# Modulation weights issued by GpSimd's queue instead of SyncE's, in a two-layer encoder trunk

## The chip, the cores and the metric

The kernel runs on one core of a Trainium2 chip. The metric is the device time of one execution in microseconds (us), and the median of three runs is 2218.4 us. TensorE (PE), VectorE (DVE), ScalarE (ACT), GpSimd (POOL) and SyncE (SP) each work through their own instructions in order and wait for each other by semaphores. A DMA is issued by one engine's queue and moves its data on the core's 16 DMA engines.

## What is computed

The input x has 256 positions of 2048 features and passes two layers. Each layer normalises x, scales and shifts it by a modulation, mixes positions (layer 0 by means over windows, layer 1 by the HGRN recurrence), adds the gated result, and does the same again with a SwiGLU feed-forward part. The modulation is what the change is about: per layer, one vector of 2048 values times a matrix of 2048 x 12288, cut into six parts.

```python
cond = jax.nn.silu(c)
for layer in range(DEPTH):
    mod = cond @ w_ada[layer] + b_ada[layer]
    sh_m, sc_m, g_m, sh_f, sc_f, g_f = jnp.split(mod[:, None, :], N_MOD, axis=-1)
    h = rms_norm(x, norm_mix_gain[layer]) * (1.0 + sc_m) + sh_m
    ...
    x = x + g_m * y
    h = rms_norm(x, norm_ffn_gain[layer]) * (1.0 + sc_f) + sh_f
    x = x + g_f * swiglu(h, w_ffn_in[layer], w_ffn_out[layer])
```

All is float32. The matrices w_ada come in 384 loads of 512 KB, beside 696 loads of that size for all other weights.

## The kernel before

**Main products.** Every large product is done in steps of one 128-row tile of weights (128 x 512) against both blocks of 128 positions. ScalarE rounds a pair of tiles to its high part (w_hi, L905), VectorE takes the difference to the low part (w_lo, L1230), and TensorE forms hi x hi, lo x hi and hi x lo: six matmuls a step (L589 to L591). SP loads the pairs (`load_w`, L369 to L375) into four slots of `raw`; a slot is free when its low part has been taken. `w_hi` and `w_lo` have four slots each too. `START`, `A0`, `OUT0`, `H0`, `C_H` and the like are step or chunk numbers: the first feed-forward product of layer 0 begins at step `A0`, HGRN's at `H0` (chunk `C_H`).

**Modulation.** The 24 units of the modulation are 1024 columns each, and each takes 16 loads of 128 rows by 1024 columns. The first seven units are the head (`HEAD`, L109): nothing can start without them. Their loads use a ring of 16 slots, of which 0 to 3 lie in `ada` and 4 to 15 in `ada_head`. TensorE multiplies the first 6 to 9 loads of a head unit (`multiply_loads`, L609 to L619), VectorE folds the others into an accumulator (`fold`, L1257 to L1292; L1276 for a unit's first fold, L1279 for the rest), and TensorE sums that over its partitions (L624). Unit 6 is the last: 9 loads are multiplied and loads 9 to 15 folded. The other 17 units (`BEHIND`, L111) use only the four slots of `ada`. VectorE folds them one at a time between the low parts of weights, at steps written down by hand: `due` (L37) spreads the 16 folds of a unit over the steps of its span (`SPAN`, L121). Which slot a load takes, and how often that slot was used before, is told by `ada_slot` (L155): load n takes the slot of load n - 4, and waits until that has been folded (L392).

**Who issues the loads.** SP issues everything in one order. In the head it issues unit after unit with the pool layer's weights between them (L421 to L441). After it, `load_chunk` (L406 to L414) goes through the same steps as VectorE: the pair of the step, then the modulation loads that are due at the step:

```python
            def load_chunk(src, at, first, n, loaded=0):
                for s in range(n):
                    if s % 2 == 0 and s >= loaded:
                        k = first + s
                        load_w(src[k * P:(k + 2) * P, at:at + CH])
                    for span in SPAN.values():
                        for _ in due(t.get("step"), KD, *span):
                            load_ada()
                    t.tick("step")
```

Because `load_w` waits for a slot of `raw`, SP runs four pairs ahead of VectorE, and so do the modulation loads. A unit's load 4 also brings its two bias rows of 2 KB (L382 to L389), which wait for the unit that used them before. GpSimd makes constants at the start (L493 to L520) and, when the last product before HGRN is done, those of HGRN (L522 to L537). It issues no DMA.

Of the kernel before, what the change touches and what calls it, by code (L numbers as in the profile page):

```python
# [13 lines left out]
P = 128  # L14
CH = 512
# [25 lines left out]
def build(nc, x, c, norm_mix_gain, norm_ffn_gain, w_ada, b_ada, pool_w, pool_scale, hgrn_w_in,  # L41
          hgrn_w_out, hgrn_norm_gain, hgrn_lb, w_ffn_in, w_ffn_out, final_gain, out):
    D = x.shape[2]
# [87 lines left out]
    def in_columns(u):  # L131

        return u < len(HEAD) and not is_gate(u)
# [30 lines left out]
    with ctx:  # L164
# [3 lines left out]
        def sem(name):  # L168
            return ctx.enter_context(nc.semaphore(name))
# [88 lines left out]

        raw_loaded = [sem(f"raw_loaded{i}") for i in range(RAW)]
        ada_loaded = [sem(f"ada_loaded{i}") for i in range(ADA_HEAD)]  # L260
        ada_free = [sem(f"ada_free{i}") for i in range(ADA_HEAD)]
        params_loaded = sem("params_loaded")
        x_loaded = sem("x_loaded")
# [83 lines left out]

        def ada_arrived(eng, n):
            slot, before = ada_slot(n)
            eng.wait_ge(ada_loaded[slot], 16 * (before + 1))  # L350

        def ada_used(eng, n):
            slot, before = ada_slot(n)
# [5 lines left out]
        def buffer_uses(u):  # L359

            return u - 1 if u < len(HEAD) else u

        block = ctx.enter_context(nc.Block())

        @block.sync
        def _(sp):
# [7 lines left out]
                sp.dma_start(raw[:, slot], src.rearrange("(a p) n -> p a n", p=P)).then_inc(raw_loaded[slot], 16)  # L374
                t.tick("raw")  # L375

            def load_ada():
                u, k = t.get("ada") // KD, t.get("ada") % KD
                layer, section, half = UNITS[u]
                mixed = section == MIX_F  # L380
                at = SH_F * D + half * CH if mixed else section * D + half * UW
                if k == ADA and not in_columns(u):  # L382
                    n = rows_before(u)
                    if n > 1:
                        sp.wait_ge(unit_summed, 2 * (n - 1))
                    for r in range(2):
                        row = 64 * (n % 2) + 32 * r
                        col = at + r * (D if mixed else CH)
                        sp.dma_start(bias[row:row + 1, :], b_ada[layer:layer + 1, col:col + CH]).then_inc(bias_loaded[n % 2], 16)  # L389
                slot, before = ada_slot(t.get("ada"))  # L390
                if before:
                    sp.wait_ge(ada_free[slot], before)  # L392
                block = w_ada[layer, k * P:(k + 1) * P]
                if mixed:
                    block = block[:, SH_F * D:(SC_F + 1) * D].rearrange("p (a d) -> p a d", a=2)[:, :, half * CH:(half + 1) * CH]
                    into = ada_buffer(slot).rearrange("p (a n) -> p a n", a=2)
                    sp.dma_start(into, block).then_inc(ada_loaded[slot], 16)  # L397
                else:
                    sp.dma_start(ada_buffer(slot), block[:, at:at + UW]).then_inc(ada_loaded[slot], 16)  # L399
                t.tick("ada")  # L400

            def load_unit(first=0, last=KD):
                for _ in range(first, last):
                    load_ada()

            def load_chunk(src, at, first, n, loaded=0):  # L406
                for s in range(n):
                    if s % 2 == 0 and s >= loaded:
                        k = first + s
                        load_w(src[k * P:(k + 2) * P, at:at + CH])  # L410
                    for span in SPAN.values():
                        for _ in due(t.get("step"), KD, *span):
                            load_ada()
                    t.tick("step")  # L414

            at = 0
            for src in (c, norm_mix_gain, norm_ffn_gain, hgrn_norm_gain, hgrn_lb):
# [50 lines left out]
            load_ffn_in(1)  # L468
            for n in range(NCH):
                if n == NCH - 1:  # L470
                    assert t.get("ada") == KD * len(UNITS)
                    for slot in range(2):
                        ada_used(sp, t.get("ada") - ADA + slot)
                    sp.dma_start(fgain, final_gain.rearrange("(a n) -> a n", a=1).to_broadcast([P, D])).then_inc(fgain_loaded, 16)
                load_chunk(w_ffn_out[1], n * CH, 0, KF)
            last = D - CH
# [15 lines left out]
        def _(pool):  # L492
# [25 lines left out]
            for _, w, m, cols_of in pieces:  # L518
                pool.affine_select(out=m, in_=m, compare_op=ALU.is_ge, fill=0.0, base=w - 1,
                                   pattern=[[-1, cols_of]], channel_multiplier=1).then_inc(band_begun, 1)  # L520

            multiplied(pool, C_H - 1)  # L522
            pool.memset(keep[:, :], 1.0).then_inc(hgrn_consts, 1)
            pool.memset(masks[:, :, :], 1.0).then_inc(hgrn_consts, 1)
# [9 lines left out]
            for j, h in enumerate(LEVELS):  # L534
                m = masks[:, j, :].rearrange("p (b o) -> p b o", o=h)
                pool.affine_select(out=m, in_=m, compare_op=ALU.is_ge, fill=0.0, base=h - 1,
                                   pattern=[[2 * h, P // (2 * h)], [0, h]], channel_multiplier=-1).then_inc(hgrn_consts, 1)  # L537

        @block.tensor
        def _(pe):  # L540
# [682 lines left out]
        def _(dve):  # L1223
# [33 lines left out]
            def fold():  # L1257
                u = t.get("unit")
                first, last = folded(u)
                k = first + t.get("folds")  # L1260
                n = u * KD + k
                slot, _ = ada_slot(n)
                a = unit_buffer(u)
                if k == first and u > 0 and turned(u - 1):
                    dve.wait_ge(parts_ready, turned_before(u))
                elif k == first and buffer_uses(u) > 0:
                    dve.wait_ge(unit_reduced, buffer_uses(u))
                ada_arrived(dve, n)
                if in_columns(u) and k == last - 1:
                    ada_used(dve, n - 1)  # L1270
                    ada_used(dve, u * KD + first - 1)
                    row = a[0:1, :].rearrange("p (a n) -> p a n", a=2)
                    dve.tensor_tensor(row, row, modp[0:1, :, :], ALU.add).then_inc(row_added, 1)
                    dve.wait_ge(row_added, columns_before(u) + 1)
                if k == first:
                    ins = dve.tensor_scalar(a, ada_buffer(slot), cond[:, k:k + 1], None, ALU.mult)  # L1276
                else:
                    ada_used(dve, n - 1)
                    ins = dve.scalar_tensor_tensor(a, ada_buffer(slot), cond[:, k:k + 1], a, ALU.mult, ALU.add)  # L1279
                ins.then_inc(ada_free[slot], 1)  # L1280
                t.tick("folds")
                if k == last - 1:
                    if not in_columns(u):
                        ada_used(dve, n)
                        at = rows_before(u)
                        dve.wait_ge(bias_loaded[at % 2], 32 * (at // 2 + 1))
                        for r in range(2):
                            row = 64 * (at % 2) + 32 * r
                            b = a[row:row + 1, r * CH:(r + 1) * CH]
                            dve.tensor_tensor(b, b, bias[row:row + 1, :], ALU.add).then_inc(unit_summed, 1)  # L1290
                    t.tick("unit")
                    t.n["folds"] = 0  # L1292
# [562 lines left out]
```

## Time and profile before

| | |
|---|---|
| runs | 2217.2, 2218.4, 2220.11 us (median 2218.4) |
| profiled execution | 2218.21 us, of which the span is 2216.5 us |
| TensorE busy | 2164.0 us, 98% |
| VectorE busy | 1663.0 us, 75% |
| ScalarE busy | 998.9 us, 45% |
| GpSimd busy | 17.9 us, 1% |
| DMA | 574.38 MB, mean 259 GB/s |

The span runs from the first to the last instruction of one profiled execution, and every position in time below is counted from its start. Busy time counts an engine's work, not its waits. In the rows, `out<-in` are the program's names of the tiles, `xN` is a count of instructions, and `SPq` is the DMA queue of SP. PEclk is the clock granted to TensorE, 1.00 being the full 2.4 GHz.

### The profile page before, as it was taken

How to read it: one execution, taken by the hardware profiler on the slowest of the kernel's cores; microseconds unless marked ns; L12 is line 12 of the kernel's file. 1: busy time of each engine (PE TensorE's matmuls, PEld its weight loads, DVE VectorE, ACT ScalarE, POOL GpSimd, SP SyncE). 2: the span in 40 equal slices, each digit the busy share in tenths (PEclk: the TensorE clock that was granted, in tenths of full speed). 3: DMA queues.
4: the chain of work that ended last, by engine and by line, in shares of the span. 5: the costliest groups of instructions: out<-in, count | busy, mean ns of one | idle time of the engine just before them, and what ended most of it. 6: DMA issues, size and time to landing. Idle time of an engine off the chain costs nothing.

```text
span 2216.5 us, 25207 instructions
## 1 busy us (share of the span) xinstructions
PE 2164.0 (98%) x9785; PEld 1758.4 (79%) x9785; DVE 1663.0 (75%) x1713; ACT 998.9 (45%) x1116; POOL 17.9 (1%) x77
## 2 busy tenths in 40 slices
PE   7999999999999999999999999999999999999998
PEld 3557887888888888788888888878888888888886
DVE  5778899999988876578787888677755678456644
ACT  3224544444444443464645455544454444444343
POOL 1000000000000000100000000000000000000000
PEclk9999999999999999999999999999999999999999
DMA  9999998999898986476656664568866687658764
GB/s 374 406 399 343 337 335 307 317 324 318 308 346 307 330 295 238 143 240 205 210 171 208 200 199 135 180 245 304 299 184 191 189 262 260 181 190 290 242 213 139
DMA packets 250356, 574.38 MB, mean 259 GB/s; under 512 B 17558, under 2 KB 17750, under 8 KB 249724
## 3 DMA queue, kind: packets, MB, share of 16 engines
q1 hardware_dynamic: 250236, 572.77, 75.7%
q8 instruction: 77, 1.26, 0.2%
q14 instruction: 43, 0.35, 0.0%
HBM read 570.60 MB, written 2.10 MB: 258 GB/s over the span
## 4 chain that ended last, share of the span: by engine, by line
PE 89%; DVE 4%; SPq 2%; DMA 2%; issue 2%; ACT 0%; DVEq 0%; ACTq 0%
PE prod L589 27%; PE prod L591 27%; PE prod L590 27%; DVE acc L1279 2%; PE small L832 2%; DMA ada_head<-in_w_ada 2%; PE small L660 1%; SPq L399 1%; PE modp L617 1%; SPq L397 1%; DMA pscale<-in_pool_scale 1%; PE modp L624 0%; PE small L806 0%; PE modp L651 0%; SPq L374 0%
## 5 line engine op out<-in xcount | busy, mean ns | idle before, releaser
L905 ACT ACTIVATE w_hi<-raw 128x1024 fp32r<-128x1024 f32 x696 | 736.3, 1061 | 1026.6 <-PE prod L591 937.9
L1230 DVE TENSOR_TENSOR w_lo<-raw,w_hi 128x1024 fp32r<-128x1024 f32 x696 | 847.7, 1222 | 430.1 <-ACT w_hi L905 428.5
L589 PE MATMUL prod<-w_hi,h_hi 128*128 128x512 f32 x2072 | 820.9, 396 | 4.9 <-issue 1.9
L591 PE MATMUL prod<-w_hi,h_lo 128*128 128x512 f32 x2072 | 809.2, 391 | 0.0
L590 PE MATMUL prod<-w_lo,h_hi 128*128 128x512 f32 x2072 | 808.1, 390 | 0.0
L589 PEld LDWEIGHTS prod<-w_hi,h_hi 128*128 128x128 f32 x2072 | 390.6, 189 | 87.0 <-issue 3.4
L591 PEld LDWEIGHTS prod<-w_hi,h_lo 128*128 128x128 f32 x2072 | 389.9, 188 | 82.4
L590 PEld LDWEIGHTS prod<-w_lo,h_hi 128*128 128x128 f32 x2072 | 390.8, 189 | 79.6 <-issue 1.4
L1279 DVE SCALAR_TENSOR_TENSOR acc<-ada,cond,acc 128x1024 f32<-128x1024 f32 x255 | 325.9, 1278 | 0.4
L589 PE MATMUL prod<-w_hi,g_hi 128*128 128x512 f32 x688 | 268.9, 391 | 0.0
L591 PE MATMUL prod<-w_hi,g_lo 128*128 128x512 f32 x688 | 267.7, 389 | 0.0
L590 PE MATMUL prod<-w_lo,g_hi 128*128 128x512 f32 x688 | 267.7, 389 | 0.0
L590 PEld LDWEIGHTS prod<-w_lo,g_hi 128*128 128x128 f32 x688 | 129.2, 188 | 27.2 <-issue 0.5
L589 PEld LDWEIGHTS prod<-w_hi,g_hi 128*128 128x128 f32 x688 | 129.2, 188 | 27.1 <-issue 0.5
L591 PEld LDWEIGHTS prod<-w_hi,g_lo 128*128 128x128 f32 x688 | 129.2, 188 | 26.9
L617 PE MATMUL modp<-ada,cond_rows 128*128 128x512 f32 x112 | 57.1, 669 | 11.6 <-DMA brows<-in_b_ada 7.0
L617 PEld LDWEIGHTS modp<-ada,cond_rows 128*128 128x128 f32 x112 | 23.6, 216 | 41.7 <-issue 38.8
L832 PEld LDWEIGHTS small<-qdec,kdec 128*128 128x128 f32 x448 | 54.3, 191 | 2.2
L832 PE MATMUL small<-qdec,kdec 128*128 128x64 f32 x448 | 53.0, 271 | 0.0
L660 PE MATMUL small<-ident,tok 128*128 128x128 f32 x272 | 38.0, 286 | 9.8 <-issue 7.9
L660 PEld LDWEIGHTS small<-ident,tok 128*128 128x128 f32 x272 | 33.5, 147 | 15.6 <-issue 9.2
L617 PE MATMUL modp<-ada_head,cond_rows 128*128 128x512 f32 x96 | 42.3, 592 | 0.0
(182 smaller groups left out, 1088.4 us busy)
## 6 DMA issues: line engine op xcount, KB each, us to landing
raw<-in_w_ffn_in SPq DMA_DIRECT2D x352, 512.0 KB, 4.7
ada<-in_w_ada SPq DMA_DIRECT2D x300, 512.0 KB, 6.2
raw<-in_w_ffn_out SPq DMA_DIRECT2D x176, 512.0 KB, 4.5
raw<-in_hgrn_w_in SPq DMA_DIRECT2D x128, 512.0 KB, 3.9
ada_head<-in_w_ada SPq DMA_DIRECT2D x84, 512.0 KB, 15.0
raw<-in_hgrn_w_out SPq DMA_DIRECT2D x32, 512.0 KB, 3.7
raw<-in_pool_w SPq DMA_DIRECT2D x8, 512.0 KB, 15.7
xs<-in_x SPq DMA_DIRECT2D x2, 1024.0 KB, 17.1
```

What stands on the lines that cost most here:

```text
L397: sp.dma_start(into, block).then_inc(ada_loaded[slot], 16)
L399: sp.dma_start(ada_buffer(slot), block[:, at:at + UW]).then_inc(ada_loaded[slot], 16)
L589: pe.matmul(o, hi[:, k, ts], wh, start=(begin and s == 0), stop=False)
L590: pe.matmul(o, hi[:, k, ts], wl, start=False, stop=False)
L591: mm = pe.matmul(o, lo[:, k, ts], wh, start=False, stop=(end and s == n - 1))
L617: mm = pe.matmul(modp[:, o], cond_rows[:, k], ada_buffer(slot)[:, o * CH:(o + 1) * CH], start=(k == 0), stop=(in_columns(u) and k == n_row ...
L660: mm = pe.transpose(small[half][:, o:o + P], block_of(tb, 2 * half + j), ident[:, :])
L832: mm = pe.matmul(small[b][:, o:o + H], kdec[:, b, hd, blk * P:(blk + 1) * P], qdec[:, b, hd, blk * H:(blk + 1) * H], start=True, stop=True)
L905: act.activation(w_hi[:, slot], raw[:, r], ACT.Copy).then_inc(hi_ready, 1)
L1230: dve.tensor_tensor(w_lo[:, slot], raw[:, r], w_hi[:, slot], ALU.subtract).then_inc(lo_ready, 1)
L1279: ins = dve.scalar_tensor_tensor(a, ada_buffer(slot), cond[:, k:k + 1], a, ALU.mult, ALU.add)
```

## The change

The 17 units behind the main products are loaded by GpSimd's queue. `load_ada` becomes a function of the engine that issues; SP calls it for the seven head units, and no longer in `load_chunk`. GpSimd calls it without regard to steps: 176 loads (the 11 units whose spans begin before HGRN) after its first constants, and 96 after HGRN's constants. A load waits only until its slot is free. The loads behind the head count on semaphores of their own (`ada_behind`, `bias_behind`), and those who wait for them wait on these. The folds stay at their steps.

```diff
+        ada_behind = [sem(f"ada_behind{i}") for i in range(ADA)]
+        bias_behind = [sem(f"bias_behind{i}") for i in range(2)]
...
         def ada_arrived(eng, n):
             slot, before = ada_slot(n)
-            eng.wait_ge(ada_loaded[slot], 16 * (before + 1))
+            behind = n - len(HEAD) * KD
+            if behind >= 0:
+                eng.wait_ge(ada_behind[slot], 16 * (behind // ADA + 1))
+            else:
+                eng.wait_ge(ada_loaded[slot], 16 * (before + 1))
...
+        def load_ada(eng, t):
+            u, k = t.get("ada") // KD, t.get("ada") % KD
...
+            slot, before = ada_slot(t.get("ada"))
+            if before:
+                eng.wait_ge(ada_free[slot], before)
...
+                eng.dma_start(ada_buffer(slot), block[:, at:at + UW]).then_inc((ada_loaded if u < len(HEAD) else ada_behind)[slot], 16)
+            t.tick("ada")
...
             def load_unit(first=0, last=KD):
                 for _ in range(first, last):
-                    load_ada()
+                    load_ada(sp, t)
...
                         load_w(src[k * P:(k + 2) * P, at:at + CH])
-                    for span in SPAN.values():
-                        for _ in due(t.get("step"), KD, *span):
-                            load_ada()
-                    t.tick("step")
...
+            t = Tally()
+            t.tick("ada", len(HEAD) * KD)
+            n_early = KD * sum(first < H0 for first, _ in SPAN.values())
+            for _ in range(n_early):
+                load_ada(pool, t)
             multiplied(pool, C_H - 1)
             pool.memset(keep[:, :], 1.0).then_inc(hgrn_consts, 1)
...
+            for _ in range(KD * len(BEHIND) - n_early):
+                load_ada(pool, t)
...
-                        dve.wait_ge(bias_loaded[at % 2], 32 * (at // 2 + 1))
+                        bias_arrived(dve, u)
```

## Rows read from the trace of the kernel before

**Rows 1.** The page: the span, and busy time of each engine

```profile
span 2216.5 us, 25207 instructions
...
PE 2164.0 (98%) x9785; PEld 1758.4 (79%) x9785; DVE 1663.0 (75%) x1713; ACT 998.9 (45%) x1116; POOL 17.9 (1%) x77
```

**Rows 2.** Waits of TensorE, 184 to 2216 us: total, times, longest

```profile
PE small L660 <- issue: 7.9, 2, 4.0
PE small L660 <- DVE tok L1365: 1.9, 2, 1.0
PE prod L589 <- DVE part_value L1575: 1.8, 2, 1.6
PE prod L589 <- DVE part_gate L1575: 1.1, 2, 0.7
```

**Rows 3.** Busy time by stretch: engines (instructions), granted clock, DMA share, GB/s

```profile
184.00:290.00 106.00, 106.00 (x469) 87.22 (x468) 94.63 (x91) 58.70 (x61) 0.00 (x0) 0.99 0.94 340
290.00:400.00 110.00, 106.97 (x474) 86.54 (x473) 109.20 (x112) 42.93 (x46) 0.00 (x0) 1.00 0.90 320
400.00:700.00 300.00, 300.00 (x1366) 247.50 (x1365) 278.53 (x269) 136.49 (x141) 0.00 (x0) 1.00 0.91 324
```

**Rows 4.** The chain that ended last, 150 to 185 us: start, duration, what

```profile
155.24 11.31 DMA ada_head<-in_w_ada
...
176.70 3.57 PE modp L624 x16
...
182.17 0.77 PE prod L589
```

**Rows 5.** Waits of SP's queue, 184 to 2180 us, the largest for modulation slots

```profile
SPq L399 <- DVE acc L1279: 34.4, 28, 3.1
```

**Rows 6.** VectorE by line, 290 to 400 us: count, busy and mean, idle before

```profile
L1279 DVE SCALAR_TENSOR_TENSOR acc<-ada,cond,acc 128x1024 f32<-128x1024 f32 x30 | 38.4, 1278 | 0.2
...
L1365 DVE TENSOR_SCALAR tok<-xs,rstd 128x512 f32<-128x512 f32 x4 | 1.8, 480 | 0.0
L1369 DVE CAST h_hi<-feat 128x512 fp32r<-128x512 f32 x4 | 1.7, 420 | 0.0
L1276 DVE TENSOR_SCALAR acc<-ada,cond 128x1024 f32<-128x1024 f32 x2 | 1.5, 744 | 0.0
```

**Rows 7.** Timeline: VectorE's last fold before HGRN, and GpSimd's HGRN constants

```profile
854.27 1.28 DVE L1279 SCALAR_TENSOR_TENSOR acc<-ada,cond,acc 128x1024 f32<-128x1024 f32 x1
...
927.21 0.95 POOL L523 MEMSET keep<- 128x1024 bf16 x1 [916.44 <-PE prod L563]
...
928.51 1.81 POOL L525 MEMSET kdec<- 128x2048 f32 x1
```

**Rows 8.** Timeline of TensorE: the first four loads of unit 6

```profile
157.14 7.13 PE L617 MATMUL modp<-ada,cond_rows 128*128 128x512 f32 x16 [1.11 <-ACT gate L931]
```

**Rows 9.** Timeline of SP's queue: unit 6, and unit 7's first loads

```profile
138.11 8.92 SPq L397 DMA_DIRECT2D ada<-in_w_ada  x4
147.07 15.84 SPq L397 DMA_DIRECT2D ada_head<-in_w_ada  x12
162.96 3.08 SPq L397 DMA_DIRECT2D ada<-in_w_ada  x2
```

**Rows 10.** Tile ada_head, 140 to 185 us: time from issue to landing

```profile
DMA to landing us min/median/max: 11.3/11.5/12.6
```

**Rows 11.** Timeline of VectorE: folds 9, 10 and 15 of unit 6

```profile
165.30 0.75 DVE L1276 TENSOR_SCALAR acc<-ada_head,cond 128x1024 f32<-128x1024 f32 x1 [1.78 <-DMA ada_head<-in_w_ada]
...
166.58 1.29 DVE L1279 SCALAR_TENSOR_TENSOR acc<-ada_head,cond,acc 128x1024 f32<-128x1024 f32 x1
...
175.36 1.28 DVE L1279 SCALAR_TENSOR_TENSOR acc<-ada_head,cond,acc 128x1024 f32<-128x1024 f32 x1
```

**Rows 12.** Timeline of SP's queue: one modulation load issued without backlog

```profile
185.92 0.37 SPq L397 DMA_DIRECT2D ada<-in_w_ada  x1
```

More of the change, by code:

```diff
@@ L349, in ada_arrived, with bias_arrived @@
             slot, before = ada_slot(n)
-            eng.wait_ge(ada_loaded[slot], 16 * (before + 1))
+            behind = n - len(HEAD) * KD
[3 more added lines that the diff above has]
+                eng.wait_ge(ada_loaded[slot], 16 * (before + 1))
+        def bias_arrived(eng, u):
+            at, head = rows_before(u), rows_before(len(HEAD))
+            if u < len(HEAD):
+                eng.wait_ge(bias_loaded[at % 2], 32 * (at // 2 + 1))
+            else:
+                eng.wait_ge(bias_behind[at % 2], 32 * ((at - head) // 2 + 1))
         def ada_used(eng, n):
@@ L361, in buffer_uses @@
             return u - 1 if u < len(HEAD) else u
+        def load_ada(eng, t):
+            u, k = t.get("ada") // KD, t.get("ada") % KD
+            layer, section, half = UNITS[u]
+            mixed = section == MIX_F
+            at = SH_F * D + half * CH if mixed else section * D + half * UW
+            if k == ADA and not in_columns(u):
+                n = rows_before(u)
+                if n > 1:
+                    eng.wait_ge(unit_summed, 2 * (n - 1))
+                for r in range(2):
+                    row = 64 * (n % 2) + 32 * r
+                    col = at + r * (D if mixed else CH)
+                    eng.dma_start(bias[row:row + 1, :], b_ada[layer:layer + 1, col:col + CH]).then_inc((bias_loaded if u < len(HEAD) else bias_behind)[n % 2], 16)
+            slot, before = ada_slot(t.get("ada"))
+            if before:
+                eng.wait_ge(ada_free[slot], before)
+            block = w_ada[layer, k * P:(k + 1) * P]
+            if mixed:
+                block = block[:, SH_F * D:(SC_F + 1) * D].rearrange("p (a d) -> p a d", a=2)[:, :, half * CH:(half + 1) * CH]
+                into = ada_buffer(slot).rearrange("p (a n) -> p a n", a=2)
+                eng.dma_start(into, block).then_inc((ada_loaded if u < len(HEAD) else ada_behind)[slot], 16)
+            else:
+                eng.dma_start(ada_buffer(slot), block[:, at:at + UW]).then_inc((ada_loaded if u < len(HEAD) else ada_behind)[slot], 16)
+            t.tick("ada")
         block = ctx.enter_context(nc.Block())
@@ L375, in load_w @@
                 t.tick("raw")
[L377 to L400, printed above, removed]
             def load_unit(first=0, last=KD):
                 for _ in range(first, last):
-                    load_ada()
+                    load_ada(sp, t)
             def load_chunk(src, at, first, n, loaded=0):
@@ L470, in _ @@
                 if n == NCH - 1:
-                    assert t.get("ada") == KD * len(UNITS)
                     for slot in range(2):
-                        ada_used(sp, t.get("ada") - ADA + slot)
+                        ada_used(sp, KD * len(UNITS) - ADA + slot)
                     sp.dma_start(fgain, final_gain.rearrange("(a n) -> a n", a=1).to_broadcast([P, D])).then_inc(fgain_loaded, 16)
```

## The prediction

> **What bounds the kernel now.** The busy table comes first: TensorE works 2164.0 of 2216.5 us, so at most 52 us are to be had from waits at all [rows 1]. The next question is where those waits are. TensorE's own list of waits from 184 us, when the first feed-forward products run, to the end holds 12.7 us, in four entries [rows 2]: 7.9 and 1.9 us stand before transposes between two layers, and 1.8 and 1.1 us before a main product that waits until VectorE has emptied a bank. No entry names a weight (raw, w_hi, w_lo) or a modulation load. The table by stage says the same [rows 3]: TensorE is busy 106.00 of 106.00 us from 184 to 290 and 300.00 of 300.00 from 400 to 700, although the DMA engines are at 0.94 and 0.91 of their time. Between 290 and 400 it loses 3.0 us, and VectorE is busy 109.20 of 110 us there: VectorE limits that stretch, not a load.
>
> Before 184 us it is different: modulation units 0 to 6 must be computed before the products can start, and the chain of waits goes through DMA. Its last link is the load of unit 6 issued at 155.24 us, which lands 11.3 us later; from there VectorE folds the rest of the unit, TensorE sums the columns at 176.70, and the first product starts at 182.17 [rows 4]. So 155 to 182 us is the only stretch in which the order of these loads can set the end.
>
> **Removed from SP's queue: 272 loads of 512 KB and 34 bias rows.** Units 7 to 23 are 17 units of 16 loads, with two bias rows each. After the head, SP waited for their slots, the largest entry being 34.4 us in 28 waits [rows 5], and weights queued behind each wait for at most 3.1 us. Worth: 0, because TensorE waits for no weight after 184 us [rows 2]; what hides the gap are the four weight pairs split ahead. VectorE does not wait for these loads either: in the stretch that it limits, its folds had 0.2 us of idle time before them in all, which is also all that earlier arrival could give there [rows 6]. The chain between layers (9.8 us) waits for no load, and stays.
>
> **Added to GpSimd's queue: the same 306 DMA issues, each behind a wait for its slot.** What is queued behind those waits is the second set of GpSimd's constants. They start at 927.21 us, when the product before HGRN is done, and the last fold of the 176 loads put ahead of them is at 854.27, so they are 73 us clear [rows 7]. Cost 0. The bias rows' wait, for the unit two uses before, is passed by the time that it is reached. The 96 later loads follow the constants, as they did in time. VectorE's new wait counts another semaphore and is as many waits as before: 0. The same DMA engines carry the same bytes.
>
> **Moved: the first four of them, unit 7's loads 0 to 3.** This is the term that costs. Their slots are slots 0 to 3 of the ring, and these have their last head user in unit 6, loads 0 to 3. TensorE multiplies these four from 157.14 in 7.13 us [rows 8], so the slots come free at 158.9, 160.7, 162.5 and 164.3 us. Today SP reaches the four loads only at 162.96 us, behind every load of unit 6 [rows 9], and as they stand in the same queue they land behind them. With a queue of their own they start at 158.9, while SP's loads of unit 6 take 11.5 us from issue to landing [rows 10]: some nine loads are then still under way.
>
> How much do four loads take? The 12 loads of unit 6 leave SP from 147.07 until the next group begins at 162.96, so the saturated engines take 15.89 / 12 = 1.32 us for one [rows 9]. Four take 5.3 us. VectorE's chain waits for load 10 of unit 6, which landed at 166.6 [rows 4, 11]. No row has two loading queues at once, so the share is a choice. Bounds: 0, if the newcomers are served behind the backlog; 5.3 us, if all four are served ahead of load 10. With equal shares from 159.3 us, the new queue has done its 5.3 us at 169.9; load 10 then lacks 7.3 - 5.3 = 2.0 us and lands at 171.9 rather than 166.6: the full 5.3. With a third of the share load 10 is 3.3 us late, and the unit's last load, issued at about 161.7, lands at 173.2 + 5.3 = 178.5 where its fold stood at 175.36 [rows 11]: 3.2 us. I take equal shares, 5.3, as both queues have work without a break.
>
> The Trainium skill, DMA: Bandwidth & Descriptors, section Queues, rings and completion order, says that each DMA engine goes round the queues that have work, a packet at a time. No row before shows it; by it the sum would be the same 5.3.
>
> What follows moves as one: the folds of unit 6 (four are back to back after load 10), the row addition, the last fold, the column sums, the first product: 182.17 becomes 187.5. TensorE already idles there and already sums the columns in 3.57 us, so I add no clock cost. Nothing later gives the time back, since TensorE is full from 184 us on [rows 3]. The loads have the same state then as today, four slots and four weight pairs full.
>
> **The sum.** 2218.2 us for the profiled execution (span 2216.5 and 1.7 around it), plus 0 + 0 + 5.3, is 2223.5. The profiled execution lies 0.2 under the median of the runs, 2218.4, so the forecast is 2223.7 us, slower by 0.24%. About 0.2%, or 4.4 us, is what a measurement of this kernel can tell from no change.
>
> **Rival 1, the delay does not reach TensorE: 2218.4 us, not slower.** Its place is the same four loads. The last fold of unit 6 stands 2.2 us after its load lands (175.36 against 173.2), so it bears that much. The delay is gone if the four start near 171 us, 12 us later than their slots allow, or if they get under a seventh of the engines while unit 6 is on its way (14 us x 1/6 = 2.3). For it: GpSimd's issue path is in no row, and nine loads are ahead. Against it: its queue is otherwise empty, and the slots are free from 158.9. Chance 0.18.
>
> **Rival 2, GpSimd holds up VectorE: about 2236 us.** The place is 290 to 400 us, where VectorE has 0.8 us to spare and 30 folds, so about 30 loads are issued there too [rows 3, 6]. Whatever an issue takes from VectorE goes to TensorE. Nearest rows for an issue: SP's own, 0.37 us, and GpSimd's longest instruction, 1.81 us [rows 7, 12]. That gives 30 x 0.4 = 12 us at the low price (30 x 1.8 = 54 at the high one), and 0 if the two do not touch. With 12 and the 5.3: 2235.7. Against it: at 0 to 9 us both engines work side by side without a visible price, though no row joins a GpSimd DMA and VectorE. If only the ten operations with one input in this stretch (L1365, L1369, L1276) met an issue, at 0.37 us each it would be 3.7 us at most [rows 6]. Chance 0.18.
>
> The Trainium skill, SBUF — State Buffer, section Who interferes with whom, states that copies, casts and scalar operations of VectorE can take a port pair that it shares with GpSimd, and that the one that comes second is blocked; a DMA from GpSimd needs that pair for its descriptors. No trace here shows this yet; by it those ten operations are the ones at risk, and the larger price would not arise.
>
> **Rival 3, the smoother loads help: 2215.4 us.** Without delay at the start, and with the 3.0 us lost from 290 to 400 gone because weights come earlier. Against it: VectorE, not a load, fills that stretch. Chance 0.04. Even then it stays within 0.2%.
>
> **How the numbers follow.** The main case has 0.60; its own range, from the two shares, is 2221.6 to 2223.7, and I give it 0.65 to come out over 4.4 us. Slower by over 0.2%: 0.60 x 0.65 + 0.18 = 0.57. Faster by over 0.2% needs a gain in none of the cases; 0.03 is left for what I have not seen. Within 0.2%: 0.40. The range goes from just under rival 1 to the low price of rival 2: 2217.5 to 2235.
>
> **What would show it.** In the changed profile, GpSimd's first load should start at 158 to 160 us, SP's weights should follow unit 6 directly, load 10's fold should begin near 171.9 instead of 166.6 and the first product near 187.5; from there to the end the two traces should be equally long. If the first product still starts at 182, rival 1 is right. If VectorE's operations at L1276, L1365 or L1369 grow, or the stretch from the first product to the end is longer, it is rival 2. A wait of TensorE for w_lo, or of VectorE for ada, after the first product would make the reasoning wrong, and so would a product stage that became shorter than now.

## The result and the profile after

The changed kernel takes 2226.3 us (median of 7 runs, 2224.9 to 2226.4) where the kernel before takes 2218.4 beside it: 1.0033 times as long, with a 95% interval of 1.0023 to 1.0042. It is slower, by about 7.9 us. Its profiled execution took 2226.4 us, 8.2 more than the one of before. Lines of the code have moved by 16: L605 to L607 are the main products, L1381 and L1385 the two operations of VectorE between layers. L397 and L399 are the modulation loads in both kernels.

The page of the changed kernel, busy table and the DMA lines (issues: count, size, median us from issue to landing):

```profile
span 2224.7 us, 25207 instructions
...
PE 2165.3 (97%) x9785; PEld 1758.5 (79%) x9785; DVE 1663.3 (75%) x1713; ACT 998.1 (45%) x1116; POOL 183.3 (8%) x383
...
q1 hardware_dynamic: 208952, 430.08, 57.5%
q0 software_dynamic: 40256, 142.70, 19.1%
...
ada<-in_w_ada POOLq DMA_DIRECT2D x272, 512.0 KB, 5.7
```

TensorE and VectorE have the work that they had, to 1.3 and 0.3 us [rows 1]. Only GpSimd grew. So the 8.2 us are idle time of TensorE, or work that came later. The last lines confirm that the change does what it says: 272 loads are issued by GpSimd, and its software queue (q0; SP's is q1) carries 142.70 MB.

**Where the time enters.** The two kernels run the same 8352 main-product matmuls in the same order, so the start of the i-th in one trace minus its start in the other gives the delay at each point:

```
place                              before      after     delay   added there
first main product                 182.17     186.84     4.67    4.67
last product at the slow clock     (10)       (14)       5.53    0.86
product that waits for part_gate   206.0      212.27     6.3     0.7
main product near 317 us           317                   6.9     0.6
product that waits for part_value  322.29     330.43     8.14    1.3
last product                                             8.16    0.0
```

Between the layers, near 940 and 1470 us, it moves up by 0.6 us and back, by the clock and the waits there. So there are three terms: the start (4.7), the clock (0.9), and 2.6 us between 193 and 330 us. After 330 us nothing that lasts is added in 1890 us.

**The start.** GpSimd's own timeline from 150 us (start, duration, what ended the wait before it):

```profile
159.34 0.86 POOL L397 DMA_DIRECT2D ada<-in_w_ada  x1 [148.57 <-PE modp L633]
161.05 0.74 POOL L397 DMA_DIRECT2D ada<-in_w_ada  x1 [0.85 <-PE modp L633]
162.76 0.72 POOL L397 DMA_DIRECT2D ada<-in_w_ada  x1 [0.98 <-PE modp L633]
164.48 0.72 POOL L397 DMA_DIRECT2D ada<-in_w_ada  x1 [0.99 <-PE modp L633]
```

The four loads start as each slot comes free. How long the loads take from issue to landing, first those of unit 6 (SP's), then GpSimd's four:

```profile
DMA to landing us min/median/max: 11.4/14.4/17.1
```

```profile
DMA to landing us min/median/max: 7.1/7.5/8.2
```

Before, unit 6's took 11.3, 11.5 and 12.6 [rows 10]. The four came later and landed sooner; the twelve paid. How the 16 DMA engines were shared meanwhile is told by the queues' packets from 164 to 171 us (packets, MB, share of the engines' time):

```profile
q0 software_dynamic: 484, 1.79, 66.7%
q1 hardware_dynamic: 483, 0.92, 36.5%
```

As many packets came from one queue as from the other, but GpSimd's are twice as long (3.7 KB on average against 1.9), so it moved two thirds of the bytes. It began late, though: its first data packet moved at 163.62, 4.3 us after the issue. The chain of waits in this stretch, and VectorE's timeline of the folds:

```profile
156.10 17.12 DMA ada_head<-in_w_ada
173.25 1.29 DVE acc L1295
...
181.37 3.59 PE modp L640 x16
```

```profile
169.92 1.28 DVE L1295 SCALAR_TENSOR_TENSOR acc<-ada_head,cond,acc 128x1024 f32<-128x1024 f32 x1 [2.60 <-DMA ada_head<-in_w_ada]
173.25 5.45 DVE L1295 SCALAR_TENSOR_TENSOR acc<-ada_head,cond,acc 128x1024 f32<-128x1024 f32 x4 [1.25 <-DMA ada_head<-in_w_ada]
180.03 1.28 DVE L1295 SCALAR_TENSOR_TENSOR acc<-ada_head,cond,acc 128x1024 f32<-128x1024 f32 x1
```

Before, the first of these folds stood at 166.6 and the back-to-back group followed it at 168.58. Now that load is 3.3 us late, the next one is later still (173.25), and from there VectorE works with hardly a pause: the last fold stands at 180.03 instead of 175.36 [rows 11], 4.7 us later, and so do the column sums and the first product.

TensorE's timeline there, and the windows of its slow stretch (window: length, then busy time and count of PE, PEld, DVE, ACT, POOL; granted clock; DMA share; GB/s), of the changed kernel and of the one before:

```profile
186.84 0.77 PE L605 MATMUL prod<-w_hi,h_hi 128*128 128x512 f32 x1 [1.90 <-issue]
...
192.95 0.40 PE L607 MATMUL prod<-w_hi,h_lo 128*128 128x512 f32 x1
```

```profile
186.84:192.95 6.11, 6.11 (x15) 4.76 (x15) 5.93 (x9) 2.93 (x5) 1.51 (x2) 0.50 0.32 104
```

```profile
182.17:186.73 4.56, 4.56 (x11) 3.62 (x12) 4.39 (x7) 2.37 (x4) 0.00 (x0) 0.54 0.23 44
```

The first products run at a granted clock of 0.50 to 0.54, the 1.2 GHz level. Before, ten main products were run so, now fourteen; one costs 0.43 us there and 0.23 at the full clock. Four more at 0.2 us each are most of the 0.86.

**The stretch behind it.** Windows of the changed kernel with the columns as above:

```profile
184.00:290.00 106.00, 103.58 (x447) 84.84 (x447) 90.94 (x93) 56.88 (x62) 21.43 (x36) 0.96 0.92 331
290.00:400.00 110.00, 105.73 (x467) 84.85 (x467) 107.49 (x110) 44.45 (x47) 16.16 (x31) 1.00 0.91 312
400.00:700.00 300.00, 300.00 (x1362) 247.36 (x1361) 279.52 (x269) 135.45 (x139) 46.19 (x88) 1.00 0.92 324
```

Of the 2.4 us that TensorE lacks in the first, 1.9 are the gap just ahead of the first product, which now falls into this window, and 0.5 the wait at 212.27. In the second TensorE is idle for 4.3 us where it was for 3.0 [rows 3], and VectorE, which had 0.8 us to spare, has 2.5: it was itself kept waiting. From 400 to 700 us all is as before. The list of TensorE's waits from 195 us on names what was added:

```profile
PE small L676 <- issue: 7.9, 2, 4.0
PE prod L605 <- DVE part_value L1591: 3.0, 2, 1.6
PE small L676 <- DVE tok L1381: 2.4, 2, 1.4
PE prod L605 <- DVE part_gate L1591: 1.1, 2, 0.7
PE prod L605 <- ACT part_gate L1034: 0.5, 1, 0.5
```

Against [rows 2], part_value went from 1.8 to 3.0, the transposes at L676 (near 940 us) from 1.9 to 2.4, and a wait of 0.5 for ScalarE, at 212.27, is new. A wait for part_value is one for VectorE, late with emptying a bank. Did its operations grow? Its groups by line from 290 to 400 us (busy us, mean ns; idle before them), and the first of them in the kernel before:

```profile
L1246 DVE TENSOR_TENSOR w_lo<-raw,w_hi 128x1024 fp32r<-128x1024 f32 x38 | 46.2, 1217 | 2.0 <-ACT w_hi L921 1.9
...
L1381 DVE TENSOR_SCALAR tok<-xs,rstd 128x512 f32<-128x512 f32 x4 | 1.8, 480 | 0.0
L1385 DVE CAST h_hi<-feat 128x512 fp32r<-128x512 f32 x4 | 1.7, 420 | 0.0
L1292 DVE TENSOR_SCALAR acc<-ada,cond 128x1024 f32<-128x1024 f32 x2 | 1.5, 745 | 0.0
```

```profile
L1230 DVE TENSOR_TENSOR w_lo<-raw,w_hi 128x1024 fp32r<-128x1024 f32 x37 | 44.9, 1219 | 0.3 <-ACT w_hi L905 0.2
```

They did not: 480, 420 and 745 ns are what [rows 6] have. What changed is the first row: VectorE now waits 2.0 us for w_hi, before 0.3. ScalarE makes w_hi from raw, and in two places raw lands later. From issue to landing the weights of pairs 15 to 18 (before issued from 189 us on; pairs are counted from 0 over the whole kernel) took 7.2 to 8.3 us before and 9.6 to 11.5 after, those of pairs 43 to 48 (from 268 us on) 4.1 to 6.9 before and 5.6 to 8.8 after. Over all weights issued between 184 and 330 us, before and after:

```profile
DMA to landing us min/median/max: 3.6/6.8/9.4
```

```profile
DMA to landing us min/median/max: 3.7/6.2/11.5
```

So the median weight does not land later; it is the longest landings that grew. The cover shrinks with them. The **lead** of a weight pair, the start of its first product minus the end of its w_lo, tells it where TensorE's waits don't. At pairs 16, 43, 49 and 57 it was 4.4, 3.7, 4.0 and 1.9 us before, and is 2.2, 2.6, 2.4 and 0.6 after. At pair 16 ScalarE rounds a late weight first and so empties its bank (part_gate) late. From pair 49 on VectorE has no time to spare, so what it lost at pairs 43 to 49 stays lost, although the weights land in time again. It then empties the bank that pair 58 needs behind that pair's low part:

```profile
328.03 1.22 DVE L1246 TENSOR_TENSOR w_lo<-raw,w_hi 128x1024 fp32r<-128x1024 f32 x1
329.16 1.22 DVE L1591 TENSOR_TENSOR part_value<-prod,part_value 128x1024 f32<-128x1024 f32 x1
```

This is why TensorE stops with 0.6 us of lead left: the bank comes 1.2 us after the weight. A short lead alone costs nothing: pair 36 has 1.0 us in both traces, and no time is lost there.

### The profile page after: what moved, and what is told of

Its sections match the earlier page's. It is cut to its first block, busy times and chain, and to the rows that moved or that the text cites. A ratio compares the mean times of both kernels' runs of the same rounds, so it can differ in the third digit from the quotient of the medians.

```text
span 2224.7 us, 25207 instructions
## 1 busy us (share of the span) xinstructions
PE 2165.3 (97%) x9785; PEld 1758.5 (79%) x9785; DVE 1663.3 (75%) x1713; ACT 998.1 (45%) x1116; POOL 183.3 (8%) x383
## 3 DMA queue, kind: packets, MB, share of 16 engines
q0 software_dynamic: 40256, 142.70, 19.1%
## 4 chain that ended last, share of the span: by engine, by line
PE 86%; DVE 5%; DMA 4%; SPq 2%; issue 2%; ACT 1%; DVEq 0%; ACTq 0%
PE prod L605 26%; PE prod L607 26%; PE prod L606 26%; DVE acc L1295 3%; PE small L848 2%; DMA ada_head<-in_w_ada 2%; PE small L676 1%; DMA raw<-in_w_ffn_in 1%; SPq L399 1%; SPq L397 1%; PE modp L633 1%; DMA pscale<-in_pool_scale 1%; DVE w_lo L1246 0%; PE modp L640 0%; PE small L822 0%
## 5 line engine op out<-in xcount | busy, mean ns | idle before, releaser
L605 PE MATMUL prod<-w_hi,h_hi 128*128 128x512 f32 x2072 | 821.3, 396 | 6.7 <-DVE part_value L1591 3.0
L607 PE MATMUL prod<-w_hi,h_lo 128*128 128x512 f32 x2072 | 809.3, 391 | 0.0
L605 PEld LDWEIGHTS prod<-w_hi,h_hi 128*128 128x128 f32 x2072 | 390.7, 189 | 89.8 <-DVE part_value L1591 4.4
L607 PEld LDWEIGHTS prod<-w_hi,h_lo 128*128 128x128 f32 x2072 | 390.2, 188 | 82.9
L605 PE MATMUL prod<-w_hi,g_hi 128*128 128x512 f32 x688 | 268.8, 391 | 0.0
L399 POOL DMA_DIRECT2D ada<-in_w_ada x256 | 136.8, 535 | 1595.7 <-DVE acc L1295 928.7
L607 PE MATMUL prod<-w_hi,g_lo 128*128 128x512 f32 x688 | 267.7, 389 | 0.0
L605 PEld LDWEIGHTS prod<-w_hi,g_hi 128*128 128x128 f32 x688 | 129.1, 188 | 27.2 <-issue 0.5
L607 PEld LDWEIGHTS prod<-w_hi,g_lo 128*128 128x128 f32 x688 | 129.1, 188 | 26.9
L676 PE MATMUL small<-ident,tok 128*128 128x128 f32 x272 | 38.0, 286 | 10.3 <-issue 7.9
L676 PEld LDWEIGHTS small<-ident,tok 128*128 128x128 f32 x272 | 33.6, 147 | 16.1 <-issue 8.9
```

The costliest lines, as they stand in the source:

```text
L399: eng.dma_start(ada_buffer(slot), block[:, at:at + UW]).then_inc((ada_loaded if u < len(HEAD) else ada_behind)[slot], 16)
L605: pe.matmul(o, hi[:, k, ts], wh, start=(begin and s == 0), stop=False)
L607: mm = pe.matmul(o, lo[:, k, ts], wh, start=False, stop=(end and s == n - 1))
L676: mm = pe.transpose(small[half][:, o:o + P], block_of(tb, 2 * half + j), ident[:, :])
```

## The experiments

**Theory A:** the start costs 4 to 5 us by the order of the four loads alone. **Theory B:** the 2.6 us come from GpSimd's queue beside the weights, as such; against it stand C, the loads are merely issued too early, and D, the delayed start itself causes the 2.6. Every run is also read as above: first product, and the delay that is added up to pair 60 (near 328 us, clock term included).

**First load held until unit 6 has landed.**

```
+            pool.wait_ge(ada_loaded[ADA_HEAD - 1], 16 * len(HEAD))
             for _ in range(n_early):
                 load_ada(pool, t)
```

> GpSimd's queue has all 272 loads as in the changed kernel, but its first waits until the last load of unit 6 has landed. Theory A (the four loads that go ahead of unit 6 cost 4.7 us up to the first product, and 0.9 us more of slow clock behind it): the first product starts at 182.2 us again with the short slow stretch, and the time falls by 5.5 us to 2220.8; what is left over the kernel before is some 2.5 us from the first spans of folds. Theory B (each load issued by GpSimd costs by itself, wherever it stands: 8 us over 272 loads): the time falls by under 1 us, to 2225.5 or more. If holding only shifts the lateness into the folds that follow, the first product is at 182 but the folds of unit 7 wait for their loads and the time stays above 2223.

Measured: 2221.6 against 2218.7, ratio 1.0013 (1.0004 to 1.0023); profiled span 2219.3. Timelines of GpSimd and of TensorE:

```profile
173.17 3.04 POOL L397 DMA_DIRECT2D ada<-in_w_ada  x4 [162.41 <-DMA ada_head<-in_w_ada]
```

```profile
182.52 0.76 PE L606 MATMUL prod<-w_hi,h_hi 128*128 128x512 f32 x1 [1.90 <-issue]
```

One wait, and the first product is back to 0.35 us from where it was. 1.7 us are still added behind it, so the delayed start is not their only cause (against D).

**Only the first two early.** The same wait before the third load.

```
-            for _ in range(n_early):
+            for i in range(n_early):
+                if i == 2:
+                    pool.wait_ge(ada_loaded[ADA_HEAD - 1], 16 * len(HEAD))
```

> As the run with the first load held, but two of the four loads still go ahead of unit 6 and the rest wait. Theory A: half of the bytes, so 2.6 us of delay by 1.32 us a load, less what the folds hide: first product 1.5 to 2.6 us after 182.2, time 2222.5 to 2223.5. Theory B: as the changed kernel within 1 us, 2225.5.

Measured: 2222.8 against 2218.7, 1.0017 (1.0008 to 1.0026). The first product starts at 184.08, 1.9 us late: none early 0.35, two 1.9, four 4.7. The cost goes with the number of loads that are ahead of unit 6.

**Only the first four from GpSimd, all others from SP as before.**

```
+        def by_pool(n):
+            return len(HEAD) * KD <= n < len(HEAD) * KD + ADA
...
-                load_ada(pool, t)
+                if by_pool(t.get("ada")):
+                    load_ada(pool, t)
+                else:
+                    t.tick("ada")
```

> The kernel before, with only the first four loads of unit 7 issued by GpSimd as soon as their slots are free; the other 268 stay with SP at their steps. Theory A: the whole head term and nothing else, first product at 186.8, time 2218.4 + 5.5 = 2223.9. Theory B: 4 of 272 loads cost 0.1 us, time 2218.5.

Measured: 2223.0 against 2218.7, 1.0020 (1.0010 to 1.0029); span 2221.4.

```profile
186.66 0.76 PE L618 MATMUL prod<-w_hi,h_hi 128*128 128x512 f32 x1 [1.89 <-issue]
```

TensorE's timeline has the whole start term, 4.5 us, and behind it only 0.2 us are added; the lead at pair 57 is 1.8 us as before. This is the counterpart of the run with all held. The two terms can be had apart, and what the two runs add to the span of the kernel before nearly makes up the whole: 4.9 and 2.8 are 7.7 of the 8.2. D is out.

**Held, and each load at the moment when SP would have issued it.**

```
+            def paced():
+                first, last = SPAN[t.get("ada") // KD]
+                step = first + t.get("ada") % KD * (last - first + 1) // KD
+                pool.wait_ge(lo_ready, step // 2 - RAW + 1)
...
+                paced()
                 load_ada(pool, t)
```

> As the run with the first load held, and in addition each load of GpSimd waits for the same low part of weights that SP waited for before it came to that load, so that none is issued earlier than in the kernel before. If the rest of 2.5 us comes from loads that are issued as soon as a slot is free, and so run against the weights of the dense spans: 2218.4. If it comes from the queue of their own, which shares the DMA engines with the weights instead of standing in line with them, or from the software queue: as the first-held run, about 2220.8.

Measured: 2222.1 against 2218.7, 1.0016 (1.0006 to 1.0025). Behind the first product 3.5 us are added, not fewer than in the changed kernel, and the longest landing of a weight is 12.2 us. From issue on, none of these loads came earlier than in the kernel before. So earliness is not the cause (against C).

**GpSimd's queue late only: units 7 to 17 by SP, the last six by GpSimd.**

```
+        def by_pool(n):
+            return n >= KD * (len(HEAD) + 11)
```

> GpSimd issues only the 96 loads of the last six units, from HGRN on; units 7 to 17, with the first four loads and all spans in which the low parts lead TensorE by under 4 us, are SP's at their steps as in the kernel before. If all of the cost lies in the head and in the dense spans before 400 us: 2218.7, as the kernel before within 1 us, and the delay of TensorE's products against the kernel before stays under 0.3 us outside the two places between layers. If loads from GpSimd cost wherever they stand: 96/272 of the 2.7 us that were left with the first load held, about 1 us more.

Measured: 2218.35 against 2218.36, 1.0001 (0.9992 to 1.0010). 96 loads by GpSimd in the sparser spans cost nothing. The price belongs to the dense spans ahead of 330 us.

**Held, with at most two loads under way.**

```
+            def two_under_way():
+                m = t.get("ada") - len(HEAD) * KD - 2
+                if m >= 0:
+                    pool.wait_ge(ada_behind[m % ADA], 16 * (m // ADA + 1))
```

> The first load held until unit 6 has landed, and each later load of GpSimd waits until the one two before it has landed, so at most two of them share the DMA engines with the weights instead of four. If the lead of the low parts is lost because several modulation loads take DMA time from the weights in the dense spans: the longest landing of a weight falls under 10 us again, the lead at pair 57 is 1.8 us or more, and the time is 2218.7 to 2219.5. If two are too few for the spans, VectorE waits for ada. If the number under way does not matter: 2221.6 as with the first load held.

Measured: 2222.5 against 2218.4, 1.0021 (1.0013 to 1.0030). The lists of waits from 186 to 240 us have two entries that the changed kernel lacks:

```profile
DVE acc L1303 <- DMA ada<-in_w_ada: 10.3, 9, 3.8
...
PE prod L613 <- DVE w_lo L1254: 3.0, 3, 1.8
```

Two under way are too few: VectorE now waits for the modulation loads, and TensorE, at last, for a weight. The weights' longest landing fell to 9.6 us and the lead at pair 57 was back at 1.9, as hoped, but 5.0 us are added up to pair 60, all of them before 317 us. What fewer loads under way are worth by themselves the run can't tell.

**The same loads from ScalarE's queue, which is a hardware queue.** GpSimd's loads are gone; ScalarE issues each load four steps ahead, the first ones once unit 6 has landed.

```
+            act.wait_ge(ada_loaded[ADA_HEAD - 1], 16 * len(HEAD))
+            for step in range(A0, A0 + EARLY):
+                load_due(step)
...
+                    load_due(t.get("step") + EARLY)
```

> The 272 loads are issued by ScalarE's queue, which like SP's is a hardware queue and apart from that of the weights; the first ones wait until unit 6 has landed, the others stand four steps ahead of their folds in ScalarE's order. If what is left of the cost is that of a queue of their own beside the weights: about 2221 to 2222, with the lead of the low parts lost at the same places (pairs 16 and 43). If it is that of GpSimd's software queue: the lead stays as before and the time is 2218.7 plus what some 0.4 us of issue each take from ScalarE, which has 55% of its time free: 2218.5 to 2219.5.

Measured: 2219.7 against 2218.4, 1.0005 (0.9996 to 1.0014): no difference that shows. 1.0 us is added in the dense spans. Waits of ScalarE, VectorE and TensorE from 284 to 330 us:

```profile
ACT w_hi L915 <- DVE acc L1299: 13.8, 8, 2.4
ACT w_hi L915 <- DMA raw<-in_w_ffn_in: 9.9, 4, 4.4
...
DVE w_lo L1250 <- ACT w_hi L915: 0.4, 1, 0.4
...
PE prod L599 <- DVE part_value L1595: 0.2, 1, 0.2
```

The first line is new: ScalarE now waits itself until a slot for its next modulation load is free. The queues' packets from 192 to 204 us, where both are busy (q10 is ScalarE's):

```profile
q1 hardware_dynamic: 1177, 2.28, 51.9%
q10 hardware_dynamic: 1176, 2.26, 51.8%
```

Again there are as many packets of one as of the other, but here they are of equal length, and each queue gets half of the bytes.

**The kernel before, with weights moved back.** The first two feed-forward pairs are loaded behind unit 6 and not ahead of it, and ScalarE makes their w_hi later.

```
-            load_w(w_ffn_in, ...)
-            load_w(w_ffn_in, ...)
             load_unit()
+            load_w(w_ffn_in, ...)
+            load_w(w_ffn_in, ...)
...
-            ahead()
             root()
+            ahead()
```

> The kernel before, nothing issued by GpSimd; but the first two pairs of feed-forward weights, which SP issues ahead of unit 6 and which the first product needs only at 182 us, go behind unit 6 (with the rounding of the two pairs moved behind the root on ScalarE). If the order of bytes in front of unit 6's last loads sets the first product, as the change showed in the other direction, two loads fewer ahead of them are worth up to 2 x 1.32 = 2.6 us: the first product at 179.6 to 180.5, time 2216.1 to 2217. If VectorE's folds or the pairs themselves end last then, 2218.7.

Measured: 2218.4 against 2218.4, 1.0000 (0.9991 to 1.0009). The gain that was expected is not there. The profiled execution was this kernel's longest (2221.5), and in it TensorE's products of unit 5 ran long, which put off all that follows:

```profile
129.84 9.58 PE L617 MATMUL modp<-ada,cond_rows 128*128 128x512 f32 x16 [3.90 <-DMA ada<-in_w_ada]
```

The same group took 7.10 us before, behind a wait of 3.0 us; its mean granted clock was 1.00 then and is 0.74 here. From the pool layer's next product to the first feed-forward product this trace has 37.8 us where the kernel before has 39.4, so there may be a gain that the slow group hides. What ate it in the other executions is in no trace and stays open.

**GpSimd's queue by ScalarE's rule.** For a fair comparison with the hardware queue: held, and each load four steps ahead, counted by hi_ready.

```
+                if step >= A0 + 4:
+                    pool.wait_ge(hi_ready, (step - 4 + 1) // 2)
```

> GpSimd issues the 272 loads at the moments at which ScalarE's queue did: the first four after unit 6 has landed, each later one when ScalarE has rounded the pairs before the step four ahead of its fold. Only the queue differs from the run with ScalarE's queue (and ScalarE is free of the issues). If GpSimd's software queue takes the DMA engines from the weights more than a hardware queue does: the lead of the low parts falls under 4 us near pair 16 and under 3 us at pair 49, as in the runs with the first load held, and the time is 2221 to 2222. If it was the pacing that ScalarE's run had gained by: leads of 5 us at pair 16 and 3.9 at pair 49, and 2218.4 to 2219.

Measured: 2221.3 against 2219.0, 1.0009 (1.0000 to 1.0018). Waits from 284 to 330 us, as above:

```profile
ACT w_hi L931 <- DMA raw<-in_w_ffn_in: 25.6, 14, 3.3
...
DVE w_lo L1256 <- ACT w_hi L931: 2.3, 1, 2.3
...
PE prod L615 <- DVE part_value L1601: 1.4, 1, 1.4
```

With the same bytes VectorE waits 2.3 us for w_hi instead of 0.4, and TensorE 1.4 for a bank instead of 0.2. In the stretch up to pair 60, 3.7 us are added instead of 1.0. ScalarE's 25.6 us of waiting for raw say less: in its own run it spent 13.8 us on slots and 9.9 on raw, 23.7 together. The rule is the same, the moments are so only in part. Counted from the first product, the fifth to the tenth load were issued within 0.6 us of each other in the two runs. But ScalarE came to the third and fourth about 5 us later than GpSimd, and GpSimd to the twelfth to sixteenth about 4 us later than ScalarE, partly because it waits for roundings that were themselves late.

**Four loads between the two: held until VectorE has the variance for the norm's root.** The wait ends 8 us after the first slot is free and 6 us before unit 6 has landed.

```
+            pool.wait_ge(var_ready, 2)
             for _ in range(n_early):
```

> The changed kernel, but GpSimd's first load starts only when VectorE has the variance of the second norm, near 166.5 us, so that loads 9 and 10 of unit 6 have landed. By equal shares from 167 us the last load of unit 6 lands 5.3 us late, at 178.5, against a fold that stood at 175.36: the first product at 185.3, 1.4 us less late than in the changed kernel (186.8), and the time 2226.3 - 1.4 = 2225. If only load 10 matters, as the chain of the kernel before had it: the first product at 182.2 and 2221.6.

Measured: 2222.9 against 2219.0, 1.0013 (1.0004 to 1.0022). GpSimd's and VectorE's timelines:

```profile
167.34 3.04 POOL L397 DMA_DIRECT2D ada<-in_w_ada  x4 [156.57 <-DVE rstd L1347]
```

```profile
175.88 1.28 DVE L1296 SCALAR_TENSOR_TENSOR acc<-ada_head,cond,acc 128x1024 f32<-128x1024 f32 x1
```

The first product starts at 182.60 where equal shares gave 185.3, and the last fold of unit 6 stands at 175.88, where it stands with the first load held. Only unit 6's last load was slower, 13.2 us; the newcomers needed 8.5 to 11.2. The trace shows why: GpSimd's first data packet moved at 171.61, again 4.3 us after its issue, and by then one load of unit 6 was under way. In the runs held until unit 6 has landed, the first packet came 1.6 us after the issue.

**ScalarE's queue again,** with the same edit, beside the last two runs.

> The run with ScalarE's queue a second time, beside the one that paces GpSimd like it: 2219.7, with the lead at pair 16 over 5 us and at pair 49 near 3.9 us again if that was no accident of one execution.

Measured: 2220.3 against 2219.0, 1.0004 (0.9995 to 1.0013). All profiled executions together, in us:

```
run                    first    added to   lead at      longest landing
                       product  pair 60    pair 57      of a weight, 184-330
before                   0        0         1.9           9.4
four alone (GpSimd)     +4.5      0.2       1.8           9.4
late alone (GpSimd)     -0.5      0.1       1.9           9.2
pairs behind (no GpSimd)+1.3      0.8       1.8           8.5
ScalarE's queue         +0.3      1.0       1.9           9.0
ScalarE's queue again   -0.7      0.4       1.8           9.3
held                    +0.4      1.7       0.8          10.5
from the root           +0.4      2.9       0.6          10.8
two early               +1.9      2.6       0.9          11.4
changed kernel          +4.7      3.5       0.6          11.5
held, paced as SP       +0.5      3.5       0.6          12.2
held, as ScalarE        -0.2      3.7       0.6          11.1
held, two under way     -1.3      5.0       1.9           9.6
```

The first products scatter by 1.0 us between the two executions with ScalarE's queue, and by 1.8 us between the four that are held and have equal code up to there, so a difference of one microsecond in that column means nothing. The intervals of the software and the hardware queue overlap (1.0009 against 1.0005 and 1.0004), so the medians don't separate them; the stage does, by one profiled execution of each kernel. Six kernels with all of GpSimd's loads (the one with two under way, which waits for other reasons, is left out) add 1.7 to 3.7 us and have 0.6 to 0.9 us of lead; the two with ScalarE's add 0.4 and 1.0 and keep 1.8 to 1.9, as the two do in which GpSimd's queue is off in these spans.

## Why the prediction was right, and where it missed

The sign and most of the size came out: 2223.7 forecast, 2226.3 measured, inside the range and outside the main case's own, 2221.6 to 2223.7. That the start came as near as 4.7 against 5.3 is in part luck, as two errors about the new queue went against each other. By its steps:

- **What bounds the kernel, and that 155 to 182 us is where the order of loads counts:** right. With the first load held, 4.3 of the 4.7 us of the start are gone.
- **Removed from SP's queue, worth 0:** nothing came back from it in any stretch. SP's weights now follow unit 6 directly, and TensorE had no use for that.
- **Added to GpSimd's queue, cost 0:** this step failed. Constants, bias rows and VectorE's wait cost nothing, as said. The fault is in its last sentence, that the same DMA engines carry the same bytes. They do, but not in the same turns: some of the weights that share the dense spans with GpSimd's queue land up to 11.5 us after issue instead of 9.4. It costs 2.6 us in the changed kernel.
- **Moved, four loads, 5.3:** the mechanism was right, the size a little off. The first load started at 159.34 (158.9 forecast), load 10's fold at 169.92 (171.9 forecast), load 11's at 173.25, and the first product at 186.84 (187.5 forecast): 4.7. Equal shares from the moment of issue were wrong twice: the new queue moved nothing for 4.3 us, and then two thirds of the bytes. Load 10 was 3.3 us late, and load 11, issued later, 5.3. In the run from the root, where the new queue starts too late to do harm, the same arithmetic gave 3 us and 0.4 came.
- **No clock cost:** wrong by 0.9 us. I looked at the column sums, which indeed took 3.59 us against 3.57, and not at the first products behind them, of which four more ran at the lower clock.
- **Nothing later gives the time back, since TensorE is full:** it didn't, but this reasoning missed too. A full TensorE says nothing of how near it is to running empty. At pair 57 the lead was 1.9 us before, and 0.6 is left.
- **Rival 1,** no delay: refuted by the first product. **Rival 2** had one of the right places, the limited stretch behind 290 us, where half of the 2.6 us shows, and the wrong mechanism. VectorE's operations kept their durations, 0.3 us in 1663 apart; it waited for w_hi instead. **Rival 3:** nothing in any trace for it.

On VectorE and GpSimd, the Trainium skill, SBUF — State Buffer, section Who interferes with whom, names the port pair that both use, for which the operations at L1381, L1385 and L1292 were watched. None grew (480, 420 and 745 ns). No run here shows the blocking.

On the queues, four loads that came behind nine others landed in 7.5 us while those took up to 17.1: they were not served behind the backlog. From 164 to 171 us 484 packets of theirs moved beside 483 of SP's. The Trainium skill, DMA: Bandwidth & Descriptors, section Queues, rings and completion order, has each DMA engine go round its queues by packets; with these counts this trace agrees. The share of the bytes then follows from the length of the packets, 3.7 KB against 1.9.

**What stays open:** how much of the difference between the software queue and ScalarE's comes from the packets. For the first unit behind the head, whose 16 loads are at L397, GpSimd's were the longer (from 192 to 204 us 2.35 MB in 640 packets, where ScalarE's queue had 2.26 MB in 1176); over the whole run the two are nearly alike (142.70 MB in 40256 packets, 142.69 MB in 41284), and yet the lead at pairs 48 to 57 is shorter with GpSimd. The late first packets and the different moments of issue are rivals that no run separates. Also open is what became of the gain when the first two pairs were put behind unit 6. No version tried was faster than the kernel before.

## What to carry to other kernels

Equal bytes don't make a second queue free: its loads overtake what already waits in the first, so ask which transfer is due next, and hold the new queue until that one has landed. A table of waits shows a cover only when it is gone; measure the lead of each buffer (start of its use minus end of its making), and where it is short and the engine that makes the buffer has no time to spare, expect that a late load just ahead of that stretch will be seen. If TensorE starts later behind an idle stretch, count the first products behind it at the lower clock too.

## What was unexpected of the hardware

GpSimd spent 0.72 to 0.86 us on issuing each of its first 16 loads (L397) and 0.53 us on most of the others (L399), all of 512 KB; SP spent 0.37 on one of L397 without backlog [rows 12]. All 306 issues made GpSimd busy for some 165 us of the span, and VectorE's busy time changed by 0.3 us. GpSimd's four loads landed in 7.1 to 8.2 us in the middle of a backlog of about 11.5, though their first packet moved only 4.3 us after the issue. While both queues were full, the DMA engines took as many packets from one as from the other, so the queue with the longer packets moved more bytes: 1.79 MB against 0.92. A queue whose first load was issued 6 us before the backlog had landed cost the first product 0.4 us, which is within its scatter; issued 8 us earlier, it cost 4.7. Loads by GpSimd beside a hardware queue with a DMA share of 0.91 to 0.92 made the slowest weight land 1.1 to 2.8 us later; with ScalarE's queue it landed no later (9.0 and 9.3 against 9.4).
